# Attention: stores of keys and values in 16 pieces over the heads, maxima of head 0 in a row, its page sums spread

### What is the reference?

```python
def fox_attend(q, k, v, f_q, f_k, q_pos, k_pos):
    s = jnp.einsum('bqhd,bkhd->bhqk', q, k, preferred_element_type=jnp.float32)
    s = s + jnp.swapaxes(f_q, 1, 2)[..., :, None] - jnp.swapaxes(f_k, 1, 2)[..., None, :]
    s = jnp.where(k_pos[None, :] <= q_pos[:, None], s, -1e30)
    p = jax.nn.softmax(s, axis=-1)
    return jnp.einsum('bhqk,bkhd->bqhd', p.astype(v.dtype), v)

def even_mixer(h, w_in, b_f, g_q, g_k, w_conv, w_out, conv_prev, past):
    gb, gc, xin, q, k, v, fz = jnp.split(h @ w_in, idx, axis=-1)
    conv_out, conv_new = short_conv(gc * xin, conv_prev, w_conv)
    ...
    logf = jax.nn.log_sigmoid((fz + b_f).astype(jnp.float32))
    if past is None:
        o = fox_prompt(q, k, v, jnp.cumsum(logf, axis=1))
    else:
        ...  # the 8 sequences: cached pages and the new row
        o = fox_attend(q, k_all, v_all, f_all[:, P:], f_all, P + jnp.arange(L), jnp.arange(P + L))
    y = jnp.concatenate([y_a, o.reshape(B, L, D_FOX)], axis=-1) @ w_out
    return y, conv_new, k, v, logf.astype(h.dtype)
```

### What does the change do?

- The stores of k and v of the prompt, two of 2 MB after the first loads of pages, become 16 of 256 KB, three after each head's loads of pages (after loads 2, 5 and 7) in the SyncE program; logf is stored at the start of the first such round.
- Page sum 3 moves behind the last convolution product, page sums 4 to 6 from between the maxima of head 0 to the start of its loop, sum 7 and the page maxima of the first sequence into piece 2 of head 0, and the sums of the second sequence in that head to pieces 3 to 6.
- The softmax steps of the first sequence stand one to three pieces later in head 0; in the other heads they stand where they were.

```diff
+        FIRST_PAGES = {2: (7,), 3: (8,), 4: (9,), 5: (10, 11), 6: (12, 13), 7: (), 8: ()}
+        SOFTMAX_PE = ((4, 5, 7), (1, 3, 5))
+        SOFTMAX_DVE = ((4, 5, 6, 8), (None, 3, 4, 6))
+        SOFTMAX_ACT = (6, 4)
...
             sp.wait_ge(qk_scaled, 2 * NB)
-            tok = "(b p) h d -> p b (h d)"
-            for dst, src in ((k_prompt[0, 0].rearrange(tok, p=P), QK[:, 1]), (v_prompt[0, 0].rearrange(tok, p=P), Vn[:, :, :]),
-                             (logf_prompt[0, 0].rearrange("(b p) h -> p b h", p=P), lf[:, 0:NB, :])):
-                sp.dma_start(dst, src).then_inc(kv_out, 16)
...
+            def store_tokens(piece):
+                dst, src = ((k_prompt, QK[:, 1]), (v_prompt, Vn))[piece % 2]
+                b = piece // 2
+                sp.dma_start(dst[0, 0, b * P:(b + 1) * P].rearrange("p h d -> p (h d)"), src[:, b, :]).then_inc(outs, 16)
             for h in range(NH - 1):
                 if h + 2 < NS:
                     load_query(h + 2)
+                if h == 0:
+                    sp.dma_start(logf_prompt[0, 0].rearrange("(b p) h -> p b h", p=P), lf[:, 0:NB, :]).then_inc(outs, 16)
                 for i, n in enumerate(range(8 * (h + 1) + KSLOTS, 8 * (h + 2) + KSLOTS)):
                     if n < 8 * NS:
                         load_keys(n)
                     load_values(h + 1, i)
+                    if i % 3 == 2 or i == 7:
+                        if 3 * h + i // 3 < 2 * NB:
+                            store_tokens(3 * h + i // 3)
...
-            sp.wait_ge(kv_out, 16 * 9)
+            sp.wait_ge(kv_out, 16 * 6)
+            sp.wait_ge(outs, 16 * (2 * NB + 1))
...
+                turned_at, spread_at, summed_at = SOFTMAX_PE[h > 0]
...
-                    if p == 1:
+                    if p == turned_at:
                         tops_turned(h)
-                    if p == 3:
+                    if p == spread_at:
                         top_spread(h)
-                    if p == 5:
+                    if p == summed_at:
                         sum_spread(h)
...
                 if c.c == 3:
-                    for n in range(4):
+                    for n in range(3):
                         key_scores(n)
...
             conv(V(3))
+            key_scores(3)
...
+                if h == 0:
+                    for n in range(4, 7):
+                        key_scores(n)
+                elif more:
+                    key_scores(8 * g)
                 if more:
-                    key_scores(8 * g)
                     for c in range(2):
                         key_lows(g, c)
...
-                sequence_top(h)
+                if h:
+                    sequence_top(h)
+                top, shifted, sums, weights = SOFTMAX_DVE[h > 0]
                 for p in range(2, 9):
                     if more:
                         for q in scores_at[p]:
                             peak_of(g, q)
-                        if p < 7:
-                            key_scores(8 * g + p - 1)
-                    if p == 3:
+                        for n in FIRST_PAGES[p] if h == 0 else (8 * g + p - 1,) if p < 7 else ():
+                            key_scores(n)
+                            if n == 7:
+                                sequence_tops(0)
+                    if p == top:
+                        sequence_top(h)
+                    if p == shifted:
                         sequence_shifted(h)
...
             for p in range(NP):
                 peak_of(0, p)
-                if p >= 8:
-                    key_scores(p - 4)
             shift(0)
-            sequence_tops(0)
```

More of the change, by code:

```diff
@@ L703, in _ @@
             sp.dma_start(y_sample.rearrange("b s d -> (b s) d"), ysn[:, :]).then_inc(outs, 16)
-            sp.wait_ge(outs, 16 * (NB + 1))
+            sp.wait_ge(outs, 16 * (3 * NB + 2))
             sp.wait_ge(gla_stored, 16 * NG)
@@ L1636, in denominator @@
                 if h == 0 and c == 0:
-                    act.wait_ge(kv_out, 16 * 9)
+                    act.wait_ge(kv_out, 16 * 6)
                 act.activation(r, ps[other, 2 + c, :], ACT.Ln).then_inc(a_lnd, 1)
@@ L1662, in head @@
                     exponent(h, p)
-                    if p == 4:
+                    if p == SOFTMAX_ACT[h > 0]:
                         sequence_weights(h)
@@ L2248, in head @@
                             peak_of(g, q)
-                        if p < 7:
-                            key_scores(8 * g + p - 1)
-                    if p == 3:
+                        for n in FIRST_PAGES[p] if h == 0 else (8 * g + p - 1,) if p < 7 else ():
[5 more added lines that the diff above has]
+                    if p == shifted:
                         sequence_shifted(h)
-                    if p == 4:
+                    if p == sums:
                         sequence_sums(h)
-                    if p == 6:
+                    if p == weights:
                         sequence_weights(h)
```

### What does the profiler show before the change?

How to read it: one execution, slowest core, us unless ns; L and a number is a source line. 1 busy time by engine, 2 the same in 40 slices (tenths; PEclk the granted TensorE clock), 3 DMA queues, 4 the chain that set the end, 5 groups by cost and what they waited for, 6 DMA issues and landing times.

```text
span 2845.8 us, 41717 instructions
## 1 busy us (share of the span) xinstructions
PE 2737.8 (96%) x16755; PEld 2488.3 (87%) x16755; DVE 1338.2 (47%) x2086; ACT 512.2 (18%) x825; POOL 879.8 (31%) x490
## 2 busy tenths in 40 slices
PE   5999989999999999999999999998999999999998
PEld 3899965557999999999998999944999999999998
DVE  4116778864544343433447023266355353444446
ACT  4100024441210100101013132144020101010100
POOL 2323245643133323333331332101222333333330
PEclk9999989999999999999999999989999999999999
DMA  8411168876123123223112123231311111111111
GB/s 322 126 38 45 58 214 279 286 240 221 45 89 104 61 104 104 68 81 104 38 52 89 54 89 97 78 104 56 112 45 38 52 37 52 43 53 44 44 44 60
DMA packets 208151, 275.32 MB, mean 97 GB/s; under 512 B 10758, under 2 KB 152729, under 8 KB 201100
## 3 DMA queue, kind: packets, MB, share of 16 engines
q1 hardware_dynamic: 204844, 255.93, 27.5%
q10 hardware_dynamic: 3024, 16.88, 1.5%
q0 software_dynamic: 144, 0.52, 0.0%
HBM read 245.27 MB, written 28.04 MB: 96 GB/s over the span
## 4 chain that ended last, share of the span: by engine, by line
PE 88%; DVE 7%; ACT 2%; issue 2%; DMA 1%; SPq 0%; POOL 0%; DVEq 0%; ACTq 0%
PE ps L880 69%; PE ps L910 4%; PE ps L866 2%; PE ps L1034 1%; PE ps L1190 1%; DVE xT L1906 1%; PE ps L1215 1%; DVE sc L2036 1%; PE ps L1342 1%; PE ps L1331 1%; PE ps L1370 1%; PE ps L941 1%; PE ps L1349 1%; PE ps L1379 1%; DMA ada_late<-in_w_ada_dram 1%
## 5 line engine op out<-in xcount | busy, mean ns | idle before, releaser
L769 POOL CAST whi<-stage 128x1024 fp32r<-128x1024 f32 x192 | 205.1, 1068 | 1743.5 <-PE ps L880 1272.1
L880 PE MATMUL ps<-hh,whi 128*128 128x344 f32 x2784 | 597.6, 323 | 6.4 <-issue 2.7
L880 PE MATMUL ps<-hl,whi 128*128 128x344 f32 x2784 | 591.9, 321 | 0.0
L880 PE MATMUL ps<-hh,wlo 128*128 128x344 f32 x2784 | 587.9, 319 | 0.0
L770 POOL TENSOR_TENSOR wlo<-stage,whi 128x1024 fp32r<-128x1024 f32 x192 | 514.5, 2680 | 15.4
L880 PEld LDWEIGHTS ps<-hh,whi 128*128 128x128 f32 x2784 | 466.4, 188 | 27.1 <-issue 27.0
L880 PEld LDWEIGHTS ps<-hl,whi 128*128 128x128 f32 x2784 | 471.9, 189 | 0.0
L880 PEld LDWEIGHTS ps<-hh,wlo 128*128 128x128 f32 x2784 | 464.2, 188 | 0.0
L880 PE MATMUL ps<-hid_hi,whi 128*128 128x344 f32 x1536 | 330.4, 323 | 10.7 <-DVE xT L1906 10.7
L1927 DVE TENSOR_TENSOR tmp<-tmp 128x1032 f32<-128x1032 f32 x64 | 81.4, 1271 | 539.0 <-ACT tmp L1534 539.0
L880 PE MATMUL ps<-hid_lo,whi 128*128 128x344 f32 x1536 | 326.2, 320 | 0.0
(11 more groups left out here) (353 smaller groups left out, 2521.2 us busy)
## 6 DMA issues: line engine op xcount, KB each, us to landing
stage<-in_w_ff_dram SPq DMA_DIRECT2D x128, 512.0 KB, 4.0
kpages<-in_cache_k_dram SPq DMA_DIRECT2D x128, 256.0 KB, 3.8
vpages<-in_cache_v_dram SPq DMA_DIRECT2D x128, 256.0 KB, 3.9
ada_late<-in_w_ada_dram SPq DMA_DIRECT2D x32, 1024.0 KB, 5.3
stage<-in_w_in_even_dram SPq DMA_DIRECT2D x25, 512.0 KB, 3.8
stage<-in_w_in_odd_dram SPq DMA_DIRECT2D x25, 512.0 KB, 3.8
xstore<-xT ACTq DMA_DIRECT2D x2, 4128.0 KB, 11.7
xT<-xstore SPq DMA_DIRECT2D x2, 4128.0 KB, 12.7
```

The costliest lines, as they stand in the source:

```text
L769: link(pool.tensor_copy(whi[:, u.c % 4, :], stage[:, u.c % 2, :]))
L880: last = pe.matmul(ps[:, 3 * t.par + c, 0:CH], w, x[:, c * CH:(c + 1) * CH], start=(k == 0 and q == 0), stop=(k == n - 1 and q == 2))
```

### How long did it take before?

| | |
|---|---|
| time, median of 3 runs | 2844.33 us (2840.51 to 2844.8) |
| the profiled execution: time, span | 2847.5 us, 2845.8 us |
| TensorE matmul busy | 2737.8 us (96%) |
| VectorE busy | 1338.2 us (47%) |
| ScalarE, GpSimd busy | 512.2 us (18%), 879.8 us (31%) |
| DMA | 275.32 MB, mean 97 GB/s |
| chain that ended last, by engine | PE 88%, DVE 7%, ACT 2%, issue 2%, DMA 1% |

### Faster or slower?

New time over old: 1.0024, so close to no change.

The changed kernel takes 2847.62 us (median of 18 runs, 2841.94 to 2854.41), the kernel before 2841.86 us in 18 runs timed beside it (2834.38 to 2849.68): the ratio is 1.0024, 95% interval 1.0015 to 1.0032, so it is slower by some 6 us. The profiled execution took 2848.94 us, its span is 2847.0 us.

What follows compares the result with a forecast made beforehand. Two waits of TensorE on VectorE ahead of head 0 were taken to bound the kernel where the change acts. The terms -1.5 - 6 - 1 + 2 + 1.5 gave -5 us, from 2844.3 to about 2839 us, range 2831 to 2847.

Steps and rivals of the forecast that it cites:

- The gain ahead of head 0: Before head 0, TensorE's two waits on VectorE shrink, by about 1.5 us and about 6 us.
- page sum 3 behind the last convolution product: After the last input product, the sum moves into VectorE's wait for the first turned keys; about 1.5 us go.
- maxima in a row: Before head 0's shift, maxima without page sums 4 to 7 between them follow TensorE's pace; about 6 us go.
- The 1 us from the clock: In head 0, a shorter idle stretch lifts the granted clock of 0.89, suggesting another 1 us gained.
- Head 0, charged with 2 us: Head 0's body gets about 4.5 us more VectorE work, partly covered by TensorE's slack; 2 us lost.
- TensorE's slack at the head's end: At head 0's end TensorE has some 5 us of slack, less inside, set against the added VectorE work.
- The stores, charged with 0.3 us a head: In heads 1 to 6, about 0.77 MB a head, 2.7 us of transfer, mostly hides; 1.5 us charged in all.
- The way to slower: Six heads pay 2 us each for stores, head 0 pays 4.5 us: 2852 us; chance of slower 0.13.

### Why was the prediction wrong?

**What was measured and its main cause.** The prediction had the kernel 5 us faster; the change made it slower by 0.24% (0.15 to 0.32%), some 6 us. The main cause of the loss is the 16 stores of keys and values, spread between loads of pages that are waited for: with nothing else changed they cost 0.30% (0.17 to 0.43%), as much as the whole change, while the moved page sums with the stores left ahead of head 0 cost 0.06% (-0.04 to 0.16%). The place of the stores in SyncE's program counts: with nothing else changed, the same stores of the same bytes issued where SyncE stands idle cost 0.09% (-0.03 to 0.20%). In the full change the timed runs do not confirm this, for with its stores in the idle stretch it still took 0.19% (0.07 to 0.32%) more. That the other half of the change does not make up for the stores has a second cause: what it wins ahead of head 0, 7.14 us, is lost again in head 0, 8.89 us.

**The gain ahead of head 0: right.** The prediction took 1.5 us from page sum 3 behind the last convolution product and 6 us from maxima in a row. TensorE reached the shift that head 0 starts with 7.14 us sooner. The 1 us from the clock did not come: the eight turns of the shift took 1.89 us as before, at the lower level, and over head 0 the granted clock was 0.81 against 0.90 before.

**Head 0, charged with 2 us: the step that failed first.** It grew by 8.89 us, from 31.87 to 40.76. In all seven profiles of kernels with the moved sums it took 38.2 to 44.5 us, in the three without them 31.9 to 32.0. The prediction counted some 4.5 us more VectorE work, then set TensorE's slack at the head's end against it. But TensorE needs maxima and softmax steps all through the body, and its slack at the end is of no use to them. The late work showed first in piece 2, the third of the head's 12, in the two additions ahead of the page maxima (VectorE, timeline of the kernel before, then of the kernel after):

```profile
399.55 0.37 DVE L2160 TENSOR_TENSOR sc<-sc,Lsuf 128x128 f32<-128x128 f32 x1
...
399.84 0.21 DVE L2161 TENSOR_SCALAR sc<-snew,only 8x8 f32<-8x8 f32 x1
```

```profile
408.02 1.19 DVE L2174 TENSOR_TENSOR sc<-sc,Lsuf 128x128 f32<-128x128 f32 x1
409.13 2.31 DVE L2175 TENSOR_SCALAR sc<-snew,only 8x8 f32<-8x8 f32 x1
```

They took 0.37 and 0.21 us where they stood before; beside GpSimd's multiplications of pages (2.3 to 2.5 us each) they took 3.5 us. TensorE waited 3.59 us for the maxima behind them, and its granted clock was 0.51 for the next 10.1 us. The Trainium skill, page "SBUF — State Buffer", section "SBUF: two separate sides", says that VectorE and GpSimd share a port pair which whichever of their instructions starts first holds for its whole length, on VectorE's side instructions in a 2-port mode or with two SBUF inputs; the times of these additions agree with that, and page sums, reductions of one input, stayed at 1.2 us beside GpSimd.

Piece 2 is not the cause by itself. With 2.5 us of its work left out head 0 took 38.16 us, with about 6 us left out 38.59 us; in the second case TensorE waited for softmax steps (1.01 and 1.65 us) and for ScalarE (0.91 us), and the clock fell to 0.50 in both. That the added work is paid for in one piece or another, because VectorE had no room in the middle of head 0, is argued and not shown: in the kernel before it was busy 9.62 of the 10 us from 414 to 424 us there.

**The stores, charged with 0.3 us a head: mis-sized, and the wait behind them missed.** The prediction priced their bytes against a DMA share of 0.87 and expected most of them to hide. (Six heads at 0.3 us are 1.8 us and not the 1.5 of its sum, which changes nothing.) Heads 1 to 5 grew by 4.0 us together, 0.8 us each. What grew in four of these five heads is one small softmax step of VectorE, on 8x8 elements, which runs beside a multiplication of GpSimd; here in head 1 of the kernel before, then of the kernel after (timelines of GpSimd and VectorE):

```profile
440.39 2.35 POOL L800 TENSOR_TENSOR kpages<-kpages,qbc 128x1024 f32<-128x1024 f32 x1 [1.89 <-DMA kpages<-in_cache_k_dram]
...
441.54 1.23 DVE L2167 TENSOR_SCALAR small<-ident,small 8x8 f32<-8x8 f32 x1
```

```profile
443.61 2.36 POOL L812 TENSOR_TENSOR kpages<-kpages,qbc 128x1024 f32<-128x1024 f32 x1 [2.38 <-DMA kpages<-in_cache_k_dram]
...
444.07 1.92 DVE L2181 TENSOR_SCALAR small<-ident,small 8x8 f32<-8x8 f32 x1
```

In both the step ends with the multiplication. After the change the page, and with it the multiplication, comes 0.7 us later in the head; the step takes 0.69 us more, and the head 0.71 us more; in head 5 both took 0.58 us more, while head 2 grew by 0.97 us without it. In heads 1 to 5 together the step took 5.27 us before and 8.75 us after the change, 5.05 us with the stores of the full change moved to SyncE's idle stretch; with the stores spread alone it took 8.06 us between the loads and 3.59 us in the idle stretch. VectorE's waits for multiplied pages, 1.4 us before and 9.1 us after in these heads, do not measure the cost: the full change with its stores in the idle stretch had 6.8 us of them, and heads 1 to 5 took 153.6 us, as before the change.

What the trace before would have shown was SyncE: outside one idle stretch in each round of loads it issues a load of two pages every 1.54 us, and a store pushes the loads behind it by 0.49 us, three times in a head. In the idle stretch of some 5 us, in which SyncE waits for TensorE, the same instructions cost 0.09%, which the runs do not tell from nothing. Whether the delay is SyncE's time alone or the bytes count too is not settled: with an eighth of the bytes between the loads the full change still took 0.29% (0.15 to 0.44%) more, but VectorE's waits for pages fell to 2.1 us, and of heads 1 to 5 only two were long (33.1 and 32.1 us).

**The way to slower was named rightly but given too little weight.** The prediction's counter-case, with a chance of 0.13 for slower, was that the heads pay their stores and head 0 pays its 4.5 us, for 16.5 us against 8.5. Both came true, the first in part and the second beyond its price, 4.0 and 8.9 us against 7.1, for +5.8 us by the heads of two profiles and +5.8 us by the medians. That the two agree so well is partly chance.

**What stays open.** With the stores in the idle stretch the full change stood at 0.19% (0.07 to 0.32%), though its heads account for 1.3 us only (7.1 won, 8.4 lost in head 0, heads 1 to 5 as before); the timed runs do not separate it from the change as it was, and the rest was not found. Stores issued by ScalarE gave 0.15% (0.03 to 0.26%) and decide nothing. Moving the page sums and moving the softmax steps of the first sequence to later pieces of head 0 were not tried apart, so head 0's growth belongs to the two together. How often a head is hit at its start by a stretched addition that TensorE waits 2.7 us for (34.6 and 37.4 us instead of 30.6 in two profiles) could not be counted from single profiles, and may be part of what the stores cost.

### What carries over to other kernels?

An engine that only issues transfers is a pipeline too: where it issues waited loads back to back, an added store pushes the loads behind it by its issue time (0.49 us here) until the engine next stands idle, and it is worth trying where that engine waits for another. A late load need not show as a wait: here it stretched a small step of another engine. Work taken out of a stretch where one engine idles must be followed to where it lands: slack counts at the point where the next engine needs the result, not at the end of the stage. And a wait that is removed from TensorE and put back a few us later can cost more than it gave: here 8.89 us against 7.14, with the granted clock at 0.51 for 10.1 us behind the new wait.

### What was not expected of the hardware?

- An addition on 8x8 elements took 2.31 to 2.33 us beside GpSimd's multiplication and 0.21 us without it; where TensorE waited behind it (2.7 us in two profiles), the whole head took 4 to 7 us more than its neighbours.
- Stores ahead of head 0 in the same queue delayed pages enough that, with head 0 started 7 us earlier, TensorE waited 4.78 us by way of VectorE and ScalarE, with the clock at 0.50 after it. In the kernel before, VectorE waited for no page in head 0: the early stores had been hidden by the wait that the change removed.
- A DMA instruction of 32 KB and one of 256 KB took SyncE the same 0.42 us.
